# ScalarE squares the relu in two feed-forward units, and TensorE sums eight bf16 squares in the last one

## The diff under test

In the first unit of each odd layer (pass 0, tile 0) ACT squares the relu into the bf16 operand itself, right after the relu, and DVE leaves these eight squares out. In the last unit of the kernel, the final norm's squares of tile 4 are written as bf16 by ACT and summed by eight PE matmuls with ones, placed one group behind the groups of the first product; POOL leaves that sum out. ACT makes the first two of these squares ahead of the first relu of the unit.

```diff
--- before.py
+++ after.py
@@ -438,7 +438,7 @@
 
     def direct(l, which, j):
 
-        return which == "xe" or l == 0 and which == "mix" and j < 2 or which == "fin" and j == 0
+        return which == "xe" or l == 0 and which == "mix" and j < 2 or which == "fin" and j in (0, NT - 1)
 
     def sum_key(l, which, j):
         return (l, which, "sqd", j, KC - 1) if direct(l, which, j) else (l, which, "sq", j)
@@ -495,6 +495,10 @@
             return None
         return unit_squares(l, p, i - 1)
 
+    def act_squares(l, p, i):
+
+        return (p, i) == (0, 0) and l % 2 == 1
+
     def conv_tile(t):
         return t // 4, t % 4
 
@@ -526,13 +530,8 @@
         def norm(l, which, j):
             c0, n = norm_span(l, which, j)
             if direct(l, which, j):
-                b = newbank(sum_key(l, which, j), AEV, (l, which, "ln", j))
-                w.wait_ge(ONE, "ones")
                 for k in range(KC):
-                    w.wait_ge(SQ, (l, which, j, k))
-                    pe.matmul(PS(b, n), lhsT=ones[:], rhs=SQH(nh[0] % 4, n), start=(k == 0),
-                              stop=(k == KC - 1)).then_inc(*GRP.inc((l, which, "sqd", j, k)))
-                    nh[0] += 1
+                    norm_part(l, which, j, k)
                 return
             key = (l, which, "sq", j)
             b = newbank(key, AEV, (l, which, "ln", j))
@@ -540,6 +539,16 @@
             w.wait_ge(PAD, (l, which, j, KC - 1))
             pe.matmul(PS(b, n), lhsT=ones[:], rhs=ACB(half[(l, which, j)], n), start=True,
                       stop=True).then_inc(*GRP.inc(key))
+
+        def norm_part(l, which, j, k):
+            c0, n = norm_span(l, which, j)
+            if k == 0:
+                newbank(sum_key(l, which, j), AEV, (l, which, "ln", j))
+                w.wait_ge(ONE, "ones")
+            w.wait_ge(SQ, (l, which, j, k))
+            pe.matmul(PS(bank[sum_key(l, which, j)], n), lhsT=ones[:], rhs=SQH(nh[0] % 4, n), start=(k == 0),
+                      stop=(k == KC - 1)).then_inc(*GRP.inc((l, which, "sqd", j, k)))
+            nh[0] += 1
 
         def proj(l, name, j, m, a, count, reader):
             c0, n = span(j, a)
@@ -738,6 +747,10 @@
                             w.wait_ge(HUP, (l, "ffn", j, k))
                             ins = pe.matmul(PS(b, n), lhsT=RA(s, k, c % 4), rhs=hs(k, c0, n), start=(k == 0), stop=(k == KC - 1))
                         ins.then_inc(*GRP.inc((l, "1", p, j, c)))
+                        if (l, p, i) == (nlayers - 1, 3, NT - 1) and c >= 1:
+                            norm_part(l, "fin", NT - 1, c - 1)
+                    if (l, p, i) == (nlayers - 1, 3, NT - 1):
+                        norm_part(l, "fin", NT - 1, KC - 1)
                     if p == 0 and i == 0:
                         if l % 2 == 0:
                             wout_even(l, NT - 1, range(KC))
@@ -754,7 +767,7 @@
                         bs = [newbank((l, "ff", p, "mm", j, o), XUP, (l, "ff", p, j, o)) for o in range(o0, o0 + 4)]
                         for k in range(KC):
                             s = slab_wait((l, "2", p, k // 4))
-                            w.wait_ge(DMX, (l, "act", p, j, k))
+                            w.wait_ge(AEV if act_squares(l, p, i) else DMX, (l, "act", p, j, k))
                             for o in range(o0, o0 + 4):
                                 ins = pe.matmul(PS(bs[o - o0], n), lhsT=RB(s, k % 4, o), rhs=ACTB(k, n), start=(k == 0),
                                                 stop=(k == KC - 1))
@@ -766,7 +779,7 @@
                         if o0 == 0 and l % 2 == 1 and p == 3 and i == NT - 1 and l + 1 < nlayers:
                             for g in range(4):
                                 proj(l + 1, "Z", 0, g, Z0[l + 1], AEV, (l + 1, "z", 0, g))
-                        if o0 == 0 and unit_squares(l, p, i) is not None:
+                        if o0 == 0 and unit_squares(l, p, i) is not None and (l, p, i) != (nlayers - 1, 3, NT - 1):
                             norm(*unit_squares(l, p, i))
             if l + 1 == nlayers:
                 norm(l, "fin", 0)
@@ -1023,6 +1036,7 @@
 
         def ffn(l):
             rn = []
+            prev = None
             for p in range(4):
                 for i, j in enumerate(tile_order(l, p)):
                     n = span(j, OUT0[l])[1]
@@ -1030,20 +1044,29 @@
                     if before is not None:
                         rstd(*before)
                     sq = unit_squares(l, p, i)
+                    lead = 2 if (l, p, i) == (nlayers - 1, 3, NT - 1) else 0
+                    for c in range(lead):
+                        square_k(l, "fin", NT - 1, c)
                     for c in range(8):
                         w.wait_ge(GRP, (l, "1", p, j, c))
                         q = len(rn) % 3
                         if len(rn) >= 3:
-                            w.wait_ge(DMX, rn[-3])
+                            w.wait_ge(*rn[-3])
                         elif l % 2 == 0:
                             w.wait_ge(DMX, (l, "ya", NT - 1, 0))
                         else:
                             w.wait_ge(DMX, (l, "nrm", NT - 1, 3))
-                        rn.append((l, "act", p, j, c))
+                        rn.append((AEV if act_squares(l, p, i) else DMX, (l, "act", p, j, c)))
                         act.activation(out=RT(q, n), in_=PS(bank[(l, "1", p, j, c)], n),
                                        func=AF.Relu).then_inc(*AEV.inc((l, "relu", p, j, c)))
-                        if sq is not None:
-                            square_k(*(sq[0], sq[1], tile_order(l, p)[i - 1] if sq[1] == "fin" else sq[2]), c)
+                        if act_squares(l, p, i):
+                            w.wait_ge(AEV, (l, "relu", p, j, c))
+                            if prev is not None:
+                                w.wait_ge(GRP, (l, "ff", prev[0], "mm", prev[1], KC - 1))
+                            act.activation(out=ACTB(c, n), in_=RT(q, n), func=AF.Square).then_inc(*AEV.inc((l, "act", p, j, c)))
+                        if sq is not None and c + lead < KC:
+                            square_k(*(sq[0], sq[1], tile_order(l, p)[i - 1] if sq[1] == "fin" else sq[2]), c + lead)
+                    prev = (p, j)
                     if p == 3 and i == NT - 1 and l + 1 < nlayers:
                         if l % 2 == 1:
                             v_gelu(l + 1, 0)
@@ -1471,6 +1494,10 @@
                     for c in range(8):
                         q = rn % 3
                         rn += 1
+                        if act_squares(l, p, i):
+                            if nm is not None and not last:
+                                norm_k(*nm, c)
+                            continue
                         w.wait_ge(AEV, (l, "relu", p, j, c))
                         if prev is not None:
                             w.wait_ge(GRP, (l, "ff", prev[0], "mm", prev[1], KC - 1))
```

## What the kernel has to compute

```python
def rms_norm(x, g):
    xf = x.astype(jnp.float32)
    y = xf * lax.rsqrt(jnp.mean(xf * xf, axis=-1, keepdims=True) + EPS)
    return (y * g.astype(jnp.float32)).astype(x.dtype)

for layer in range(4):                     # D_MODEL 1024, D_FF 4096
    h = rms_norm(x, norm_mix_g[layer])
    y = mixer(h, ...)                      # even: gating and pooling; odd: two convolutions
    x = x + y
    h = rms_norm(x, norm_ffn_g[layer])
    x = x + jnp.square(jax.nn.relu(h @ w_ff1[layer])) @ w_ff2[layer]
return rms_norm(x, final_norm_g)
```

## Baseline

| what | value |
|---|---|
| time, median of 3 runs | 3180.08 us (3178.01 to 3665.09) |
| span of the profiled execution, slowest core (core 7) | 3178.5 us |
| spans of the eight cores | 3163.0 to 3178.5 us |
| busy PE / DVE / ACT / POOL | 3013.6 (95%) / 1780.7 (56%) / 935.0 (29%) / 585.9 us (18%) |
| mean granted TensorE clock, core 7 | 0.984 |
| first unit of layer 1 | products start at 1103.74 us |
| first unit of layer 3 | products start at 2638.28 us |
| last unit | products start at 3143.64 us |
| chain that ended last | PE 75%, DVE 11%, issue 5%, POOL 3%, ACT 2%, DMA 2% |

### Its profile

One profiled execution on the slowest core, in us unless ns is written; L12 is line 12 of the kernel. 1 busy time (PEld: TensorE's weight loads), 2 busy tenths in 40 slices (PEclk: granted clock), 3 DMA queues, 4 the chain that ended last, 5 costly groups with the idle time before them and its releaser, 6 DMA issues.

```text
span 3178.5 us, 46051 instructions; the slowest of 8 cores (3163.0 to 3178.5 us)
## 1 busy us (share of the span) xinstructions
PE 3013.6 (95%) x15862; PEld 1433.2 (45%) x15862; DVE 1780.7 (56%) x2778; ACT 935.0 (29%) x1604; POOL 585.9 (18%) x490
## 2 busy tenths in 40 slices
PE   6889999999788999999999999999988899999998
PEld 3334444444334444444444445454443444455444
DVE  5777533347436774333588774333664567543347
ACT  3443111123442331111243431111335323211123
POOL 2243000013321230000240330000332113100012
PEclk9999999999999999999999999999999999999999
DMA  9023214031352113031130313032025303113003
GB/s 220 13 33 49 36 18 55 1 54 29 79 103 42 27 29 54 1 55 27 27 59 11 50 32 54 1 55 44 10 53 108 70 14 54 27 27 54 14 14 120
DMA packets 112718, 144.71 MB, mean 46 GB/s; under 512 B 10384, under 2 KB 84496, under 8 KB 112240
## 3 DMA queue, kind: packets, MB, share of 16 engines
q0 software_dynamic: 79520, 107.47, 20.7%
q1 hardware_dynamic: 32976, 34.30, 4.0%
HBM read 204.96 MB, written 11.45 MB: 68 GB/s over the span
## 4 chain that ended last, share of the span: by engine, by line
PE 75%; DVE 11%; issue 5%; POOL 3%; ACT 2%; DMA 2%; SPq 0%; DVEq 0%; ACTq 0%; POOLq 0%
PE ps L759 30%; PE ps L739 28%; PE ps L550 8%; DVE h_sb L1104 3%; PE ps L639 3%; DVE ws L1479 3%; POOL acc L1579 2%; PE ps L660 2%; PE ps L579 1%; PE ps L676 1%; PE ps L650 1%; DMA ring<-w_in_odd 1%; DMA ws<-ws 1%; DVE x_sb L1116 1%; POOL accb L1579 1%
## 5 line engine op out<-in xcount | busy, mean ns | idle before, releaser
L759 PE MATMUL ps<-ws,ring 128*128 128x512 bf16 (+4 forms) x5120 | 1055.8, 366 | 12.1 <-DVE ws L1479 5.5
L739 PE MATMUL ps<-h_sb,ring 128*128 128x512 bf16 (+4 forms) x5120 | 1046.6, 365 | 9.2 <-DVE ws L1289 3.6
L1116 DVE TENSOR_TENSOR x_sb<-ps,x_sb 128x512 f32<-128x512 f32 (+4 forms) x880 | 516.9, 645 | 623.7 <-PE ps L759 608.8
L1043 ACT ACTIVATE ws<-ps 128x512 f32<-128x512 f32 (+4 forms) x640 | 363.0, 567 | 1377.9 <-PE ps L739 1335.7
L759 PEld LDWEIGHTS ps<-ws,ring 128*128 128x128 bf16 x5120 | 499.6, 98 | 555.6 <-issue 35.6
L739 PEld LDWEIGHTS ps<-h_sb,ring 128*128 128x128 bf16 x5120 | 502.1, 98 | 541.5 <-issue 12.9
L1479 DVE TENSOR_TENSOR ws<-ws 128x512 bf16<-128x512 f32 (+4 forms) x640 | 499.4, 781 | 418.3 <-ACT ws L1043 417.6
L550 PE MATMUL ps<-h_sb,ring 128*128 128x512 bf16 (+6 forms) x2240 | 473.3, 367 | 16.8 <-DMA ring<-w_in_odd 8.3
L550 PEld LDWEIGHTS ps<-h_sb,ring 128*128 128x128 bf16 x2240 | 216.7, 98 | 260.7 <-issue 39.8
L1104 DVE SCALAR_TENSOR_TENSOR h_sb<-x_sb,ptab_sb,nrs 128x512 bf16<-128x512 f32 (+5 forms) x328 | 319.7, 998 | 25.9 <-ACT nrs L839 25.8
L1579 POOL TENSOR_TENSOR acc<-acc,sqb 128x512 f32<-128x512 f32 (+4 forms) x220 | 298.4, 1356 | 143.4 <-ACT sqb L805 122.3
(11 more groups left out here) (137 smaller groups left out, 1198.1 us busy)
## 6 DMA issues: line engine op xcount, KB each, us to landing
ring<-w_ff POOLq DMA_DIRECT2D x64, 1024.0 KB, 10.3
ws<-ws SPq DMA_DIRECT2D x128, 135.0 KB, 2.8
ring<-w_in_odd POOLq DMA_DIRECT2D x10, 1024.0 KB, 12.1
yT<-x_sb SPq DMA_DIRECT2D x8, 1024.0 KB, 4.1
ring<-w_in_even POOLq DMA_DIRECT2D x6, 1024.0 KB, 15.7
x_sb<-xin POOLq DMA_DIRECT2D x3, 2048.0 KB, 49.6
ring<-w_out_even POOLq DMA_DIRECT2D x4, 1024.0 KB, 30.0
ring<-w_out_odd POOLq DMA_DIRECT2D x4, 1024.0 KB, 14.3
```

Of the source, the lines that this page charges most:

```text
L739: ins = pe.matmul(PS(b, n), lhsT=RA(s, k, c % 4), rhs=hs(k, c0, n), start=(k == 0), stop=(k == KC - 1))
L759: ins = pe.matmul(PS(bs[o - o0], n), lhsT=RB(s, k % 4, o), rhs=ACTB(k, n), start=(k == 0), stop=(k == KC - 1))
L1043: act.activation(out=RT(q, n), in_=PS(bank[(l, "1", p, j, c)], n), func=AF.Relu).then_inc(*AEV.inc((l, "relu", p, j, c)))
L1116: dve.tensor_tensor(out=xs(o, c0, n), in0=PS(bank[(l, *name, "mm", j, o)], n), in1=xs(o, c0, n), op=ALU.add).then_inc(*XUP.inc((l, *name, ...
```

## Expected

PE was taken to bound the kernel nearly everywhere, except in three short units. Gains of 7.9 + 3.4 + 2.8 = 14.1 us, less 1 us for waits on ACT, left 13 us: 3167 us, range 3161 to 3176 us.

## On the chip

The edit hardly moved the run time (-0.44%).

The changed kernel takes 0.9956 of the time before, with a 95% interval of 0.9943 to 0.9968: 3180.2 us became about 3166 us, 14.0 us less (10 to 18 us by the interval). The medians over all runs (3193.5 us after, 3180.2 us before) also count executions in which one die ran at a lower clock; the ratio leaves those out.

The account below looks back on a forecast made before the run.

Parts of the forecast that it names:

- Layer 3, 7.9 us forecast: First unit of layer 3: without DVE's squares, PE's waits and slow products go, 4.9 + 0.6 + 2.4 = 7.9 us gained.
- Layer 1, 3.4 us forecast: First unit of layer 1: without DVE's squares, PE's waits of 2.1 and 1.3 us go, 3.4 us gained.
- ScalarE as the new squarer, 1 us taken off for short waits on it: Deduction from the 14.1 us sum: new short waits on ACT cost 1 us, leaving 13 us.
- The last unit, 2.8 us forecast: Last unit: DVE's group of eight scalings starts at 3158.7 instead of 3161.5 us; only these 2.8 us count.
- The eight added products: Last unit: eight products with ones add 1.8 us to PE, so the first product ends at 3152.6, not 3150.8 us.
- some 1 us: Last unit: the second product wants the sum's bank, so PE waits some 1 us for Ln.
- TensorE's much earlier finish: Last unit: PE's second half ends over 6 us sooner, but DVE is then the limit, so it does not count.
- The rival, 3186 us,: Odd layers: ACT falls behind, relus free banks late, PE waits longer; with eight added products about 3186 us; no separate chance.

## Review

### Why the prediction was right

Forecast were 3167 us, 13 us less, and no change beyond 2%; measured about 3166 us, 14 us less. The main cause of the 14 us is shown: in the first feed-forward units of layers 1 and 3 VectorE was slowed by GpSimd's adds and held TensorE up. With only these two units changed, the kernel was 9.2 us faster, and their stages 10.4 us shorter (22.8 to 19.0 us, 21.6 to 15.8 us, and 0.9 us behind the latter); with nothing changed but GpSimd made idle in these units, VectorE's squares left in place, it was 7.0 us faster, although TensorE got eight more products in each (1.8 us), and VectorE's squares fell from 1.38 to 0.42 us.

The prediction had the right waits in the right places, but its account of them was short of a step. It said that VectorE squares and scales in turn while GpSimd sums, and it took the squares away; it did not say that the same operations are more than twice as long beside GpSimd's adds (squares 1.38 to 1.49 us for 0.42, scalings 1.75 us for 0.75), and that their length, not their number, made VectorE late. Its remedy works for both reasons, so the time could not tell them apart. Luck has a part in the number too: the steps below miss by 0.2 to 1.2 us each, and in part they cancel.

- *Layer 3, 7.9 us forecast.* This was what TensorE's two waits and its products at a low clock cost there. The waits of 4.2 and 0.7 us went, as did the slow products. As a mean of eight cores the gain is 6.7 us (21.6 to 15.8 and 10.4 to 9.5 us). The difference lies in the clock: the forecast was read from one core, the slowest, whose 32 narrow products took 5.98 us; another core of the same run did them in 3.65 us and had nothing to win from the clock. On the forecast's own core it came out: 21.7 + 11.9 us before against 15.8 + 9.5 us, 8.3 us.
- *Layer 1, 3.4 us forecast.* The waits of 2.1 and 1.3 us went; 3.8 us on the median core, 3.6 us as a mean, as one core met a low clock in the first product (12.27 us where the others took 10.56 us).
- *ScalarE as the new squarer, 1 us taken off for short waits on it.* This step was wrong: TensorE has no wait at all behind its first product in either unit. ScalarE's last square in layer 3 is ready 3 us before it is read. Without this term the sum would have been 14.1 us against the measured 14.0, but then with two errors that cancel: 10.4 us for the odd units instead of 11.3, and 3.6 us for the last one instead of 2.8.
- *The last unit, 2.8 us forecast.* The eight scalings of VectorE start 3.15 us sooner, on all eight cores, and the stretch to the end is 3.6 us shorter as a mean (34.1 to 30.5 us). With only the odd units changed that stretch took 33.4 us, so the last unit's own share is 2.9 to 3.6 us. The eight added products cost 1.7 us against 1.8 forecast, and TensorE waited 1.09 us for Ln against "some 1 us". That TensorE's much earlier finish would not count was right too: its second half was done 6 us sooner, and VectorE set the end. It is 0.3 us off in VectorE's start; the other 0.5 us lies behind it, nearly all behind VectorE's last operation (4.9 and 4.4 us as means), and nothing shows it to be the change's. One step was left out: the forecast let VectorE's four adds follow TensorE's first half at once. In the kernel before that half ended at 3157.7 us and the adds came at 3160.19 us, as VectorE was still at squares of 1.4 us and four scalings of 3.80 us beside GpSimd's sum. They do follow at once now, as GpSimd is idle there and VectorE's operations are short (0.43 and 2.73 us). How much of the gain this is, and how much the earlier sum, was not run apart. The forecast did not price the lead of two squares either: without it VectorE's scalings start 2.2 us later again, on seven of eight cores.
- *The rival, 3186 us,* wanted ScalarE to fall behind in the odd units and to free the banks late. Its three operations took 1.3 us a group (relu at 2637.10, 2638.42 and 2639.72 us in layer 3) where TensorE's first product gives a group each 0.9 us, and once it waited 1.37 us for GpSimd to free a buffer. So it did fall behind that product, but TensorE has ten blocks of the mixer, 9 us, before it needs the squares or, in turn, the banks.

The low clock that the forecast counted at 0.6 and 2.4 us is shown by stretches of the kernel before in layer 3's unit (core 7: length, busy time of each engine, granted clock, share and rate of the DMA engines):

```profile
2639.00:2656.00 17.00, 13.55 (x92) 8.74 (x90) 15.52 (x18) 7.18 (x16) 11.04 (x8) 1.00 0.38 69
2656.70:2659.20 2.50, 2.44 (x8) 0.77 (x8) 2.50 (x5) 0.00 (x0) 0.00 (x0) 0.75 0.99 122
2659.90:2665.90 6.00, 5.94 (x33) 4.36 (x33) 2.27 (x5) 0.00 (x0) 0.75 (x1) 0.59 1.19 190
```

and of the changed kernel, the stretch of the same product:

```profile
2651.60:2655.20 3.60, 3.60 (x34) 3.13 (x32) 0.95 (x3) 0.00 (x0) 1.38 (x2) 1.00 0.68 96
```

After TensorE had waited 4.21 us, the granted clock was 0.75 and then 0.59 of full speed, a mean of the two levels, 1.2 and 2.4 GHz; with no wait it stayed at 1.00, and the same 32 products took 3.66 instead of 5.98 us. The Trainium skill (TensorE: Matmul & The Clock Gate, "What's actually happening") names the same two levels and says that recent activity decides between them; the rows of this core agree, with the low clock behind the wait and a full one in the changed kernel, where there was no wait. The wait alone does not settle it, though. On core 1 of the kernel before, TensorE waited almost as long, 3.88 and 1.31 us, and lost nothing to the clock:

```profile
2642.78 1.89 PE L660 MATMUL ps<-mix,ring 128*128 128x512 bf16 x8 [3.88 <-DVE x_sb L1116]
2645.97 3.65 PE L759 MATMUL ps<-ws,ring 128*128 128x256 bf16 x32 [1.31 <-DVE x_sb L1116]
```

### What to carry to other kernels

When an engine is late, look at the length of each of its operations in that stretch before counting them: here the same square took 0.42 us alone and 1.38 us beside a GpSimd add, and either moving the squares away or making GpSimd idle gave the wait back. A helper engine may fall behind the bottleneck (here 1.3 us a group against 0.9) if the bottleneck has other work queued before it needs the result. And a sum that TensorE takes in as it goes needs its inputs a step or two ahead: the same eight squares, made behind their relus instead of two ahead, cost 2.2 us of the 3.15 us by which VectorE's last scalings had come sooner.

### What the runs showed of the hardware

An operation of VectorE with two inputs in SBUF took more than twice as long beside GpSimd's adds (a square of 256 columns 0.42 and 1.38 us, a scaling 0.75 and 1.75 us), and an add with one input in PSUM took 0.69 us either way.

The price of a wait of TensorE is not fixed: in one run, waits of 4.21 and 3.88 us in the same place cost one core 2.9 us of lowered clock (0.6 us in the eight products behind it and 2.3 us in the next 32) and another core none. Behind the same wait of 1.9 us in layer 1, one core of the changed kernel took 12.27 us for a product that took the others 10.56 us, at a granted clock of 0.59 in its first 3.8 us. The cores of one execution, with equal work, are spread over 14 to 15.5 us, and the slowest of them is the metric. Cores of the kernel before (span, mean granted clock):

```profile
core 1: 3163.0 us, clock 0.987
...
core 7: 3178.5 us, clock 0.984
```

and of the changed kernel:

```profile
core 3: 3164.4 us, clock 0.983
...
core 7: 3150.4 us, clock 0.988
```

Most of that spread is there before the first touched unit, which starts 1091.3 to 1103.7 us after the first instruction before, and 1093.8 to 1103.8 us in the changed kernel. It is as large as the gain of the whole change. Which core comes out slow changes from run to run, so a difference of this size between two kernels is better read from stages than from two spans: layer 3's unit takes 15.8 us on each of the eight cores of the changed kernel. The part of the spread that the clock explains was not isolated.
